# First modulation weights loaded by column halves, and the first projection chunk computed by halves of its contraction

## The edit

The four first pieces of modulation weights are cut by output columns (512 of the 1024 columns of the scale or the shift, over the whole contraction) instead of by the contraction. With one piece of each, the scale and shift of k = 0..3 are complete. The order of loads becomes: scale half 0, x, shift half 0, first half (k = 0..3) of projection chunk 0, scale half 1, shift half 1, second half of chunk 0, and then as before with other slots. Units 0 to 3 get banks 0 to 3, and their halves h = 0 are issued between the row products; their halves h = 1 follow in the loop. The first parts of the VectorE sums (`ADA_STEPS`, `ADA_AT`) go to later turns, as do `side("g1", ...)` and `side("cols", 1)`. Each column product has one operand column of ones instead of `halves`, and fewer warming matmuls are issued.

```diff
@@ -190,7 +190,7 @@
         ptmp = [sg[:, 4, :], sg[:, 5, :]]
         zeros = sg[:, 6, :]
 
-        rows = [acc[:, v, 0:CH] for v in range(2)]
+        rows = [acc[:, n % 2, CH * (n // 2):CH * (n // 2 + 1)] for n in range(4)]
         sqbuf = probs[:, 0, 0, :]
         xn = MG.rearrange("p (t d) -> p t d", t=TT)
         xn2 = hT[:, :, :].rearrange("p a b -> p (a b)").rearrange("p (t d) -> p t d", t=TT)
...
@@ -290,16 +289,16 @@
         ysb = [carve(PR, 1024, D), carve(RT, 0, D), carve(RT, D, D)]
 
 
-        CHUNKS = [("ada", 1, 0), ("ada", 1, 1), ("ada", 0, 0), ("ada", 0, 1), ("in", 0), ("in", 1), ("ada", 2, 0),
+        CHUNKS = [("ada", 1, 0), ("ada", 0, 0), ("in", 0), ("ada", 1, 1), ("ada", 0, 1), ("in", 1), ("ada", 2, 0),
                   ("ada", 2, 1), ("in", 2), ("ada", 3, 0), ("ada", 3, 1), ("in", 3), ("ada", 4, 0), ("in", 6),
                   ("ada", 4, 1), ("in", 7), ("ada", 5, 0), ("in", 4), ("ada", 5, 1), ("in", 5), ("up",),
                   ("out", 0), ("out", 1)]
 
 
-        SLOT = [0, 1, 2, 3, 0, 1, 2, 4, 0, 2, 4, 1, 0, 0, 1, 1, 0, 0, 1, 1, 0, 1, 2]
+        SLOT = [1, 2, 4, 0, 3, 1, 2, 0, 4, 2, 0, 1, 4, 0, 1, 1, 0, 0, 1, 1, 0, 1, 2]
         at = {k: n for n, k in enumerate(CHUNKS)}
-        ADA_NOW = CHUNKS[:4]
-        ADA = [k for k in CHUNKS[4:] if k[0] == "ada"]
+        ADA_NOW = [k for k in CHUNKS[:5] if k[0] == "ada"]
+        ADA = [k for k in CHUNKS[5:] if k[0] == "ada"]
         IN = [k for k in CHUNKS if k[0] == "in"]
         UNITS = 4 * len(IN)
         U_K, U_V, U_P, U_GP, U_GA = 4, 8, 12, 16, 24
...
@@ -485,7 +484,13 @@
         FIRST_A = side_no[("A", 0)]
 
         def side_bank(n):
+            if n == 1:
+                return 6
             return 7 if n < FIRST_A or (n - FIRST_A) % 2 == 0 else 6
+
+        def unit_bank(u):
+
+            return u if u < U_K else u % 2
 
         def unit_weights(u):
             w = slot[slot_of(IN[u // 4])].rearrange("p (k n) -> p k n", k=KT)
...
@@ -525,15 +530,19 @@
                         sp.wait_ge(ada_used, ADA.index(old) + 1)
                 if k == ("out", 1):
                     sp.wait_ge(side_done, len(SIDE))
-                if k[0] == "ada":
+                if k in ADA_NOW:
+                    a = D * k[1] + CH * k[2]
+                    src = ada_v[:, :, a:a + CH]
+                    dst = slot[SLOT[n]].rearrange("p (k n) -> p k n", k=KT)
+                elif k[0] == "ada":
                     src = ada_v[:, 4 * k[2]:4 * k[2] + 4, D * k[1]:D * (k[1] + 1)]
                     dst = slot[SLOT[n]].rearrange("p (k n) -> p k n", k=4)
-                    if k == ADA_NOW[-1]:
-                        sp.dma_start(dst[:, 0:2], src[:, 0:2]).then_inc(first_half_loaded, 16)
-                        dst, src = dst[:, 2:4], src[:, 2:4]
                 elif k[0] == "in":
                     src = win_v[:, :, CH * k[1]:CH * (k[1] + 1)]
                     dst = slot[SLOT[n]].rearrange("p (k n) -> p k n", k=KT)
+                    if k == IN[0]:
+                        sp.dma_start(dst[:, 0:KT // 2], src[:, 0:KT // 2]).then_inc(first_half_loaded, 16)
+                        continue
                 elif k[0] == "up":
                     src = wup_v
                     dst = slot[SLOT[n]].rearrange("p (k n) -> p k n", k=HP)
...
@@ -541,6 +550,10 @@
                     src = wout_v[:, :, CH * k[1]:CH * (k[1] + 1)]
                     dst = slot[SLOT[n]].rearrange("p (k n) -> p k n", k=KT)
                 sp.dma_start(dst, src).then_inc(slot_loaded[SLOT[n]], 16)
+                if k == ADA_NOW[-1]:
+                    n0 = at[IN[0]]
+                    sp.dma_start(slot[SLOT[n0]].rearrange("p (k n) -> p k n", k=KT)[:, KT // 2:KT],
+                                 win_v[:, KT // 2:KT, 0:CH]).then_inc(slot_loaded[SLOT[n0]], 16)
 
             sp.wait_ge(side_drained, len(SIDE))
 
...
@@ -681,13 +694,14 @@
             def unit_half(u, h):
                 ch = IN[u // 4]
                 w = slot[slot_of(ch)].rearrange("p (k n) -> p k n", k=KT)
-                if h == 0:
+                if u == 0 and h == 0:
+                    pe.wait_ge(first_half_loaded, 16)
+                elif u == 0:
+                    chunk_here(ch)
+                elif u >= U_K and h == 0:
                     if u >= U_P:
                         pe.wait_ge(wL_ready, u - U_P + 1)
-                    elif u == 0:
-                        chunk_here(ch)
-                    if u >= 2:
-                        drained(pe, u - 2)
+                    drained(pe, u - 2)
                 m = P * (u % 4)
                 for k in range(4 * h, 4 * h + 4):
                     if u == 0:
...
@@ -697,7 +711,7 @@
                     if u in (U_K, U_V):
                         pe.wait_ge(cL_ready, KT * (u // 4 - 1) + k + 1)
                     if u < U_K:
-                        last = mm(bank[:, u % 2, :], hT[:, k, m:m + P], w[:, k, :], start=k == 0, stop=k == 7)
+                        last = mm(bank[:, unit_bank(u), :], hT[:, k, m:m + P], w[:, k, :], start=k == 0, stop=k == 7)
                         if u == U_K - 1 and k < KT - 1:
                             last.then_inc(hT_used, 1)
                     elif u < U_P:
...
@@ -802,27 +816,22 @@
                         last = mm(bank[:, b, :], uL[:, kk, :], aH[:, kk, :], start=False, stop=kk == HP - 1)
                 last.then_inc(side_done, 1)
 
-            def ada_rows(v, part_half):
-
-                n = 2 * v + part_half
-                w = slot[n].rearrange("p (k n) -> p k n", k=4)
-                for kk in range(4):
-                    if n == 3 and kk == 0:
-                        pe.wait_ge(first_half_loaded, 16)
-                    elif n < 3 or kk == 2:
-                        pe.wait_ge(slot_loaded[n], 16)
-                    k = 4 * part_half + kk
-                    for h in range(2):
-                        r = 64 * h + 32 * (k % 2)
-                        last = mm(bank[r:r + 32, 7, :], c32[:, k, :], w[:, kk, CH * h:CH * (h + 1)],
-                                  start=k < 2, stop=k >= KT - 2, tile_position=(0, r))
+            def ada_rows(n):
+
+                w = slot[slot_of(ADA_NOW[n])].rearrange("p (k n) -> p k n", k=KT)
+                chunk_here(ADA_NOW[n])
+                for k in range(KT):
+                    r = 32 * (k % 4)
+                    last = mm(bank[r:r + 32, 7, :], c32[:, k, :], w[:, k, :],
+                              start=k < 4, stop=k >= KT - 4, tile_position=(0, r))
                 last.then_inc(ada_rows_done, 1)
 
-            def ada_columns(v):
-
-                pe.wait_ge(ada_rows_out, v + 1)
+            def ada_columns(n):
+
+                pe.wait_ge(ada_rows_out, n + 1)
+                c = 8 * (n % 2) + 4 * (n // 2)
                 for m in range(KT // 2):
-                    last = mm(bank[:, 6, 8 * v + m:8 * v + KT:KT // 2], rows[v][:, P * m:P * (m + 1)], halves,
+                    last = mm(bank[:, 6, c + m:c + m + 1], rows[n][:, P * m:P * (m + 1)], ones[:, 0:1],
                               start=True, stop=True)
                 last.then_inc(ada_cols_done, 1)
 
...
@@ -834,25 +843,28 @@
                        start=True, stop=True)
 
             pe.wait_ge(c_silu, 1)
-            ada_rows(0, 0)
+            ada_rows(0)
             pe.wait_ge(consts_ready, 1)
             keep_warm(16, 6, P, P)
+            ada_columns(0)
+            ada_rows(1)
             for t in range(TT):
                 pe.wait_ge(xn_ready, t + 1)
                 x_transposes(range(6), t)
+            ada_columns(1)
             pe.wait_ge(small_loaded, 16 * SMALL)
             mm(bank[:, 6, 16:48], vecs, ident[0:32, 0:32], start=True, stop=True).then_inc(vecs_ready, 1)
-            ada_rows(0, 1)
-            ada_columns(0)
-            ada_rows(1, 0)
-            pe.wait_ge(ab1_ready, 1)
-            keep_warm(12, 6, P, P)
-            ada_rows(1, 1)
-            keep_warm(3, 6, P, P)
-            ada_columns(1)
+            unit_half(0, 0)
+            ada_rows(2)
+            unit_half(1, 0)
+            ada_columns(2)
+            ada_rows(3)
+            unit_half(2, 0)
+            ada_columns(3)
             for t in range(TT):
                 x_transposes([7], t)
-            pe.wait_ge(ab1_ready, 2)
+            unit_half(3, 0)
+            pe.wait_ge(ab1_ready, 4)
             for t in range(TT):
                 x_transposes([6], t)
 
...
@@ -860,7 +872,8 @@
                 a = u - U_P
                 if 0 <= a < STEPS:
                     scores(a)
-                unit_half(u, 0)
+                if u >= U_K:
+                    unit_half(u, 0)
                 if 0 <= a - 1 < STEPS:
                     prob_transposes(a - 1)
                 unit_half(u, 1)
...
@@ -868,9 +881,10 @@
                     qk_transposes(u - 1)
                 if 0 <= a - 2 < STEPS:
                     pv(a - 2)
-                if u in (6, 8):
-                    side("g1", u // 2 - 3)
-                if u == 11:
```

(84 more changed lines are left out.)

## The program it belongs to

```python
c_act = jax.nn.silu(c)
mod = c_act @ w_ada[l] + b_ada[l]                     # (1, 6 * 1024)
sh1, sc1, g1, sh2, sc2, g2 = jnp.split(mod, N_ADA, axis=-1)
h = modulate(rmsnorm(x, norm1[l]), sh1, sc1)          # h * (1 + sc1) + sh1
z = h @ w_in[l]                                       # (512, 1024) @ (1024, 4096)
q, k, v, p_in, ga, gp = jnp.split(z, splits, axis=-1)
q = rmsnorm(q.reshape(B, S, N_HEADS, HEAD_DIM), q_norm[l]).transpose(0, 2, 1, 3)
```

## Where the time went without the edit

| | |
|---|---|
| time, median of 3 runs | 621.61 us (621.18 to 622.19) |
| span of the profiled execution | 621.3 us |
| PE busy | 569.8 us (92%) |
| DVE busy | 305.1 us (49%) |
| ACT busy | 161.3 us (26%) |
| POOL busy | 113.2 us (18%) |
| HBM read and written | 164.84 MB and 15.74 MB |

### One profiled run, no edit

How to read it: one execution, slowest core, us unless ns; L and a number is a source line. 1 busy time by engine, 2 the same in 40 slices (tenths; PEclk the granted TensorE clock), 3 DMA queues, 4 the chain that set the end, 5 groups by cost and what they waited for, 6 DMA issues and landing times.

```text
span 621.3 us, 7424 instructions
## 1 busy us (share of the span) xinstructions
PE 569.8 (92%) x2830; PEld 341.0 (55%) x2830; DVE 305.1 (49%) x581; ACT 161.3 (26%) x348; POOL 113.2 (18%) x155
## 2 busy tenths in 40 slices
PE   3899999999989999999999999999989795969894
PEld 1544787777666667788888753343333231323342
DVE  0228889556566465138846485333223121264247
ACT  3025040345344434336303201121112010112010
POOL 3023321089100000073001002111111011101000
PEclk9999999999999999999999999899999797989999
DMA  8996665430762407030897797999999999999963
GB/s 311 393 350 244 253 242 186 166 130 6 287 256 100 172 1 271 1 136 0 310 384 289 258 391 248 367 422 419 420 419 420 420 420 420 417 419 416 385 284 138
DMA packets 43656, 173.48 MB, mean 279 GB/s; under 512 B 6464, under 2 KB 6528, under 8 KB 32868
## 3 DMA queue, kind: packets, MB, share of 16 engines
q1 hardware_dynamic: 36432, 159.40, 65.2%
q0 software_dynamic: 5600, 12.50, 5.6%
q10 hardware_dynamic: 1588, 1.10, 0.6%
HBM read 164.84 MB, written 15.74 MB: 291 GB/s over the span
## 4 chain that ended last, share of the span: by engine, by line
PE 73%; DMA 12%; DVE 6%; issue 4%; SPq 2%; ACT 1%; POOL 0%; DVEq 0%; POOLq 0%; ACTq 0%
PE bank L1036 16%; PE bank L1075 8%; PE bank L711 5%; PE bank L713 5%; PE bank L712 5%; PE bank L700 4%; DMA arena<-in_w_in_dram 4%; DMA late<-in_w_in_dram 3%; DMA arena<-y_scratch 3%; PE bank L1005 2%; PE bank L706 2%; PE bank L704 2%; PE bank L705 2%; PE bank L893 2%; PE bank L895 2%
## 5 line engine op out<-in xcount | busy, mean ns | idle before, releaser
L1036 PE MATMUL bank<-arena,hT 128*64 128x512 f32 x320 | 78.3, 633 | 14.4 <-issue 13.9
L711 PE MATMUL bank<-hT_high,w_in_parts 128*128 128x512 f32 x160 | 66.3, 414 | 0.0
L713 PE MATMUL bank<-hT_high,w_in_parts 128*128 128x512 f32 x160 | 62.7, 392 | 0.0
L712 PE MATMUL bank<-hT_low,w_in_parts 128*128 128x512 f32 x160 | 62.4, 390 | 0.0
L1821 DVE SCALAR_TENSOR_TENSOR g1b<-g1b,bank 128x256 f32<-128x256 f32 x16 | 6.7, 421 | 107.6 <-ACT g1b L1370 107.6
L1036 PEld LDWEIGHTS bank<-arena,hT 128*64 128x64 f32 x320 | 24.0, 145 | 59.7 <-issue 58.7
L1036 PE MATMUL bank<-late,hT 128*64 128x512 f32 x160 | 38.4, 627 | 6.2 <-issue 6.2
L2139 POOL DMA_INDIRECT hT<-xn_scratch,gidx x14 | 15.8, 1132 | 110.2 <-PE bank L1005 81.7
L1376 ACT COPY g1b<-bank 128x256 f32<-128x256 f32 x16 | 6.0, 372 | 114.1 <-PE bank L1058 114.1
L1551 DVE TENSOR_REDUCE st<-bank 128x2 f32<-128x256 f32 (+3 forms) x16 | 13.2, 824 | 43.1 <-PE bank L737 43.1
L713 PEld LDWEIGHTS bank<-hT_high,w_in_parts 128*128 128x128 f32 x160 | 30.0, 188 | 6.7
(11 more groups left out here) (320 smaller groups left out, 1043.4 us busy)
## 6 DMA issues: line engine op xcount, KB each, us to landing
arena<-in_w_dram SPq DMA_DIRECT2D x48, 1024.0 KB, 22.7
late<-in_w_dram SPq DMA_DIRECT2D x28, 1024.0 KB
late<-in_w_ada_dram SPq DMA_DIRECT2D x6, 2048.0 KB, 13.6
arena<-in_w_dram SPq DMA_DIRECT2D x24, 512.0 KB, 10.9
arena<-in_w_ada_dram SPq DMA_DIRECT2D x5, 2048.0 KB, 10.2
arena<-in_w_in_dram SPq DMA_DIRECT2D x4, 2048.0 KB, 7.8
late<-in_w_in_dram SPq DMA_DIRECT2D x4, 2048.0 KB, 15.8
y_scratch<-arena POOLq DMA_DIRECT2D x1, 4096.0 KB, 18.3
```

What stands on the lines that cost most here:

```text
L711: mm(bank[:, b, :], wH[:, b, k, :], hH[:, k, :], start=k == 0, stop=False)
L712: mm(bank[:, b, :], wH[:, b, k, :], hL[:, k, :], start=False, stop=False)
L713: last = mm(bank[:, b, :], wL[:, b, k, :], hH[:, k, :], start=False, stop=k == 7)
L1036: last = mm(bank[SLOTS * x:SLOTS * (x + 1), 2 + q % 2, :].rearrange("p (w f) -> p w f", w=2), xgT_of(q)[:, k, SLOTS * x:SLOTS * (x + 1)], ...
```

## Forecast, written ahead of the run

Before unit 5 the bound was to pass from TensorE to the serial VectorE chain started by unit 0's end. 621.6 + 6.6 (unit 5 late) + 1.0 (unit 12's weights late) = 629.2 us, range 625.5 to 631.5.

## On the chip

Change in run time: +2.3%.

The changed kernel takes 637.12 us (median of 4, 636.37 to 638.98) against 621.62 us for the kernel before (621.18 to 622.19): 15.5 us more, ratio 1.0233, 95% interval 1.0206 to 1.0259. It is slower, and slower than the top of the predicted range of 631.5 us. Measured a second time, in a later group of runs, it took 637.27 us against 623.11 us, ratio 1.0236 (1.0193 to 1.0278).

The account below looks back on a forecast made before the run.

Parts of the forecast that it names:

- That the first units' pace passes from TensorE to the chain: Before unit 5: early first halves delay unit 0, though unit 3 ends sooner; VectorE's serial chain then starts 8.1 us later.
- The size of that delay: Start to unit 5: first half at about 29.5 us, unit 0 done 8.1 us later, at about 52.7; net +6.6 us.
- What the chain gave back: Chain of units 0 to 3: 1.5 us returned, as sums leave units 1 and 3 and waits for TensorE work vanish.
- That nothing catches up later: From unit 5 on: TensorE had 0.2 us idle in 32 us, so the +6.6 us stays.
- The second loss: Unit 8's turn to unit 12: two sums move there, later loads start late, unit 12's weights 1 to 2 us late; 1.0 taken.

## Looking back

### Why the prediction was half right: direction and places held, both sizes were too small

**Main cause.** The kernel got slower because units 1 to 3 of the first projection chunk got their first halves ahead of the second half of unit 0, and because the modulation sums on VectorE moved to later turns. The first is the largest part of what moved the end of unit 0 from 44.75 to 56.87 us (49.87 with units 1 to 3 whole), and with it a serial chain over four units (square, sum, power, scaling on ScalarE, VectorE and GpSimd), so that unit 5 starts 9.4 us later; running units 1 to 3 whole after unit 0 again brought the kernel from 15.5 us above the kernel before to 9.6 us. The second makes the weights of unit 12 late; moving the sums back alone brought it to 8.2 us above, and the later sums alone cost the kernel before 5.0 us. With both undone it was 4.6 us above; that rest lies in the new front of the kernel and no run isolates it.

**That the first units' pace passes from TensorE to the chain.** The prediction said that putting all first halves early delays unit 0, although unit 3 ends sooner, and that the chain on VectorE starts with unit 0. The delay and the chain held; that unit 3 ends sooner did not, as its last product ended at 73.9 us, before at 66.2. In the chain of waits TensorE does not appear between 57 and 81 us: the time goes to ScalarE, GpSimd and the work that VectorE has in its program order for each unit, and TensorE waited 1.54, 2.22 and 1.09 us ahead of the transposes of units 0, 1 and 2, where before it had no gap. Here unit 0's end and the chain behind it, not the sum of TensorE's work, set the start of unit 5.

**The size of that delay: the first term that missed.** It was put at 8.1 us, with 1.5 us given back, net 6.6; it measured 12.1 us, with 2.7 us given back, net 9.4. The start of the first half was forecast for 29.5 us and came at 32.82. Of these 3.3 us, 1.0 is the second block of weights, which landed at 22.8 instead of 21.8 us; 1.7 us is its row product, 3.64 us instead of 1.92, and 0.7 us the transposes, 3.54 instead of 2.86. They ran behind a wait of 4.00 us, the row product at a granted clock of 0.50, which is TensorE's lower level, 1.2 GHz, and the transposes at a mean of 0.77. The prediction priced every product at the full clock. The change had cut products that kept the engine busy around such waits; that the clock fell for want of them isn't shown. The rest is the interleaving: 24.05 us from the first half to unit 0's end instead of 23.2, of which 0.7 us is that the two column products were counted at 1.0 us together and took 0.9 us each. In a second profile of the same kernel the low clock hit the first half instead (5.37 us instead of 3.67); the first half began at 30.44 us and unit 0 ended at 56.18 us instead of 56.87. By the Trainium skill, "TensorE: Matmul & The Clock Gate", section "What's actually happening", the gate has only two levels, and the throttled one is the default that activity releases. The 0.50 and 1.00 of these windows agree, and a value between them, as 0.77, is a mean over a stretch with both.

**What the chain gave back.** The prediction took 1.5 us for the sums that left units 1 and 3 and for two waits that vanish; it was 2.7 us. The largest part, 1.4 us, is the power on GpSimd, which took 8.4 us for the four units before and 7.0 after; 0.6 us are the waits for TensorE, and the rest is spread over small differences. Unit 3's power took 2.60 us before, when two sums ran beside it, and 1.64 us after, with VectorE idle. The Trainium skill, "SBUF — State Buffer", section "Summary: rules for kernel authors", says that where a VectorE operation has two inputs in SBUF and a GpSimd operation reads SBUF, the second one to issue blocks until the first finishes. The sums are of that kind. The power, which started 0.17 us behind the first sum of 1.3 us, took 1.0 us longer, and that agrees; the second sum, which ran beside the power, was not slowed (the two took 2.60 us), and that doesn't.

**That nothing catches up later.** The prediction read from 0.2 us idle in 32 us that a delay at unit 5 would reach the end. It did: by unit 16 the changed kernel is 15.2 us behind, and its span ends 14.8 us later.

**The second loss: the term that missed most, for its size.** The prediction named the mechanism, sums moved to unit 8's turn and loads late behind them, but sized it at 1.0 us (1 to 2). It is 5 to 6 us: TensorE stands idle for 3.4 us ahead of unit 12 in the changed kernel and 4.2 us in the kernel before with the later sums alone, and then works for more than 4 us at clock 0.50, where a product takes 0.63 us instead of 0.39, which costs some 2 us more. Two things were passed over. The weights of unit 12 are asked for only behind the sum that frees the slot ahead of them in the queue, and the two halves of that sum moved by four and three units: the request went out at 83.00 us before and at 112.02 us after (102.49 us in the kernel before with the later sums alone). In the changed kernel TensorE was ready for the weights 12.4 us later, while their transfer took 13.4 us and the cast and the split 2.3 us more. (VectorE, whose next sum of 5.25 us had also waited for a load, got free for the split at the same moment; with the later sums alone in the kernel before it was free sooner, and the transfer of 14.1 us was the whole reason.) And a stop of TensorE is paid a second time through the clock.

**What stays open.** With both losses undone, 4.6 us are left by the medians. The profiled execution of that kernel took 629.31 us, and in it unit 3's transposes start 7.1 us later than in the kernel before. Of these, 2.4 us pass before the first product and 4.6 us between it and the end of unit 0. A row product and a half unit at the lower clock make up 3.1 of the 4.6; in the other 1.5 us unit 0's half, the two last row products and their column products follow one another, with two waits of 0.81 us. The first product starts at 10.24 and 10.38 us in the two kernels with the old loads and at 10.57 to 12.65 us in six profiles with the new ones, whose pieces cut by columns take 2048 more packets for the same bytes (38480 instead of 36432 on that queue). Whether that is the reason isn't shown: the new loads were never run alone. With the added warming products the kernel was 11.2 us above the kernel before, without them 14.2 and 15.5 us in two other groups of runs; the profile with them shows no gain, so their effect isn't shown.

### What to carry to other kernels

Starting work earlier by breadth (a bit of every unit) delays the end of the first unit, and if the first unit's end starts a serial chain on other engines, that chain and not the busy engine sets the pace: look at what the first finished result releases, and finish that one first. A step that frees a buffer is part of the load path even on an engine with spare time; moved later, it comes back as a stop some units on: look at how long before its use a load is asked for, not at how long the step takes. Price a stop of TensorE with the clock behind it: here 3.4 us of idle time cost nearly 6.

### What the runs showed of the hardware that was not expected

The lower clock level isn't tied to one place. In one profile the row product after a 4.00 us wait ran at 0.50 and the half unit after the next wait of 1.81 us at full speed (3.67 us); in another the row product took the full-speed 1.92 us after a wait of 1.63 us and the half unit took 5.37 us after the same 1.81 us. With the first wait filled by warming products the half unit took 6.61 us, and in a profile of the kernel with both losses undone both places were slow (3.30 and 5.37 us). The unedited kernel before also differed by up to 4.8 us between executions on one chip (620.68 to 625.44 us), so differences of 1 or 2 us between these kernels need several executions each.
